# Four transposes of an expert step, laid one by one between the products of the last quarter of the down sums

### What is the reference?

```python
def swiglu(h, w_gate, w_up, w_down):
    return (jax.nn.silu(h @ w_gate) * (h @ w_up)) @ w_down

def moe_swiglu(h, w_router, w_gate, w_up, w_down):
    ...
    for e in range(N_EXPERTS):
        y = y + gates[:, e:e + 1].astype(t.dtype) * swiglu(t, w_gate[e], w_up[e], w_down[e])
```

### What does the change do?

From step 1 to step 54, the four transposes of step m are no longer one block behind the 24 down products of step m - 1. They lie in the last six of these: one behind the first product of each half and one behind the second. The wait for the gated values moves with them, to behind the first of the six. Steps 0 and 55 keep their blocks, as does the dense layer.

```diff
-            def down(l, i, step, bufs, t, cols, done, count, first=False, part_of=None):
+            def one_transpose(bufs, b):
+
+                return pe.transpose(ps[:, 2 * bufs, b * P:(b + 1) * P], hid[bufs][:, b * P:(b + 1) * P], ident)
+
+            def down(l, i, step, bufs, t, cols, done, count, first=False, part_of=None, laid_in=None):
...
                         pe.matmul(o, hhb, hi[:, b, c], start=(first and b == 0), stop=False, skip_group_check=True)
+                        if laid_in and b == blocks - 1:
+                            if not half:
+                                pe.wait_ge(h_ready, laid_in)
+                            one_transpose(1 - bufs, 2 * half)
                         pe.matmul(o, hhb, lo[:, b, c], start=False, stop=False, skip_group_check=True)
+                        if laid_in and b == blocks - 1:
+                            tr = one_transpose(1 - bufs, 2 * half + 1)
+                            if half:
+                                tr.then_inc(t_full, 2)
                         mm = pe.matmul(o, hlb, hi[:, b, c], start=False, stop=(b == blocks - 1), skip_group_check=True)
...
                     elif m:
-                        slot_down(m - 1)
-                        transposes(m % 2, FT, (DENSE_STEPS + m) * 2 + 2, 2)
+                        slot_down(m - 1, laid_in=(DENSE_STEPS + m) * 2 + 2)
```

More of the change, by code:

```diff
@@ L1118, in scatter, with slot_down @@
                                   start=True, stop=True).then_inc(e_full, 1)
-            def slot_down(m, part_of=None):
+            def slot_down(m, part_of=None, laid_in=None):
                 e, s = divmod(m, EXPERT_STEPS)
@@ L1128, in slot_down @@
                     pe.wait_ge(x_added, 4)
-                down(1, m % 2, step, m % 2, 0, FT, step * 2 + 2, 2, first=(s == 0), part_of=part_of)
+                down(1, m % 2, step, m % 2, 0, FT, step * 2 + 2, 2, first=(s == 0), part_of=part_of,
+                     laid_in=laid_in)
             def slots_path():
```

### What did one profiled run look like?

How to read it: one execution, slowest core, us unless ns; L and a number is a source line. 1 busy time by engine, 2 the same in 40 slices (tenths; PEclk the granted TensorE clock), 3 DMA queues, 4 the chain that set the end, 5 groups by cost and what they waited for, 6 DMA issues and landing times.

```text
span 1443.7 us, 16880 instructions
## 1 busy us (share of the span) xinstructions
PE 1421.5 (98%) x6622; PEld 1150.3 (80%) x6622; DVE 1119.5 (78%) x1277; ACT 935.8 (65%) x1234; POOL 82.5 (6%) x102
## 2 busy tenths in 40 slices
PE   7999999999999999999999999999999999999998
PEld 4885888886885778888888888888888888888886
DVE  3565455534566699989998998999999899898996
ACT  4544444424534588777777777777877777777773
POOL 2040000001031010000000000000000000000000
PEclk9999999999999999999999999999999999999999
DMA  9342565435142899999999999999999999999992
GB/s 354 112 143 106 205 234 196 153 136 199 59 151 82 325 394 389 379 385 391 367 379 388 369 378 392 371 373 389 374 372 385 388 364 376 394 379 362 398 377 90
DMA packets 180681, 435.26 MB, mean 301 GB/s; under 512 B 5557, under 2 KB 10357, under 8 KB 180469
## 3 DMA queue, kind: packets, MB, share of 16 engines
q1 hardware_dynamic: 177540, 423.11, 79.0%
q0 software_dynamic: 3056, 11.02, 1.9%
HBM read 428.33 MB, written 5.78 MB: 301 GB/s over the span
## 4 chain that ended last, share of the span: by engine, by line
PE 90%; DVE 4%; ACT 2%; POOL 1%; issue 1%; DMA 1%; SPq 0%; DVEq 0%; ACTq 0%
PE ps L1088 14%; PE ps L1090 14%; PE ps L1089 13%; PE ps L968 8%; PE ps L966 8%; PE ps L967 8%; PE ps L690 4%; PE ps L814 4%; PE ps L942 3%; PE ps L944 3%; PE ps L943 3%; DVE unit_rounded L1921 2%; PE ps L951 2%; PE ps L686 1%; PE ps L688 1%
## 5 line engine op out<-in xcount | busy, mean ns | idle before, releaser
L1921 DVE TENSOR_TENSOR unit_rounded<-wmem,unit_rounded 128x1024 fp32r<-128x1024 f32 (+1 forms) x744 | 854.1, 1210 | 77.5 <-ACT unit_rounded L1381 77.1
L1381 ACT ACTIVATE unit_rounded<-wmem 128x1024 fp32r<-128x1024 f32 (+1 forms) x744 | 719.7, 1043 | 119.8 <-PE ps L1090 59.6
L966 PE MATMUL ps<-unit_rounded,vbuf_rounded 128*128 128x512 f32 x528 | 205.7, 390 | 0.0
L968 PE MATMUL ps<-unit_rounded,stage_rounded 128*128 128x512 f32 x528 | 205.6, 389 | 0.0
L967 PE MATMUL ps<-unit_rounded,vbuf_rounded 128*128 128x512 f32 x528 | 205.4, 389 | 0.0
L1088 PE MATMUL ps<-unit_rounded,qkT_rounded 128*128 128x512 f32 x448 | 177.6, 396 | 0.8 <-DVE qkT_rounded L2084 0.8
L1088 PE MATMUL ps<-unit_rounded,hT_rounded 128*128 128x512 f32 x448 | 177.4, 396 | 0.0
L1090 PE MATMUL ps<-unit_rounded,qkT_rounded 128*128 128x512 f32 x448 | 174.8, 390 | 0.0
L1090 PE MATMUL ps<-unit_rounded,hT_rounded 128*128 128x512 f32 x448 | 174.8, 390 | 0.0
L1089 PE MATMUL ps<-unit_rounded,hT_rounded 128*128 128x512 f32 x448 | 174.5, 389 | 0.0
L1089 PE MATMUL ps<-unit_rounded,qkT_rounded 128*128 128x512 f32 x448 | 174.5, 389 | 0.0
(11 more groups left out here) (239 smaller groups left out, 1526.3 us busy)
## 6 DMA issues: line engine op xcount, KB each, us to landing
wmem<-in_w_exp_gate_dram SPq DMA_DIRECT2D x56, 2048.0 KB, 9.5
wmem<-in_w_exp_up_dram SPq DMA_DIRECT2D x56, 2048.0 KB, 10.0
wmem<-in_w_exp_down_dram SPq DMA_DIRECT2D x56, 2048.0 KB, 9.9
wmem<-in_w_in_dram SPq DMA_DIRECT2D x4, 3072.0 KB, 17.4
wmem<-in_w_ff_up_dram SPq DMA_DIRECT2D x5, 2048.0 KB, 8.9
wmem<-in_w_ff_gate_dram SPq DMA_DIRECT2D x5, 2048.0 KB, 9.1
wmem<-in_w_ff_down_dram SPq DMA_DIRECT2D x5, 2048.0 KB, 7.7
wmem<-in_w_out_dram SPq DMA_DIRECT2D x4, 2048.0 KB, 7.9
```

Of the source, the lines that this page charges most:

```text
L966: pe.matmul(o, hhb, hi[:, b, c], start=(first and b == 0), stop=False, skip_group_check=True)
L968: mm = pe.matmul(o, hlb, hi[:, b, c], start=False, stop=(b == blocks - 1), skip_group_check=True)
L1381: act.activation(quarter_r(HIGH[l][0 if last else kind], q, cols), quarter(SETS[l][i][kind], q, cols), ACT.Copy).then_inc(hi_ready[kind], 1)
L1921: dve.tensor_tensor(quarter_r(u, q, cols), quarter(u, q, cols), quarter_r(HIGH[l][0 if last else kind], q, cols), ALU.subtract).then_inc(l ...
```

### How fast was the old version?

| | |
|---|---|
| median of 3 runs | 1444.79 us |
| the profiled execution | 1445.59 us, its span 1443.7 us |
| TensorE, products | 1421.5 us busy (98%) |
| TensorE, weight loads | 1150.3 us (80%) |
| VectorE | 1119.5 us (78%) |
| ScalarE | 935.8 us (65%) |

### What did the forecast say?

The prediction took TensorE to bound the expert steps, with nothing won or lost per step from single transposes and 1.1 us lost once in step 1: 1444.8 + 1.1 = 1446 us, range 1442 to 1451.

### What happened to the run time?

The kernel needs nearly the same time, 0.22% more.

The changed kernel takes 1447.88 us (median of 9 runs, 1447.08 to 1449.37), the kernel before 1444.76 us beside it (9 runs, 1443.34 to 1445.74). The ratio is 1.0022 with a 95% interval of 1.0012 to 1.0031: slower by 3.1 us, 1.7 to 4.5 us. The profiled execution took 1447.81 us, its span is 1446.0 us, 2.3 us over the span before.

What follows compares the result with a forecast made beforehand.

Steps and rivals of the forecast that it cites:

- TensorE bounds the expert steps, and that its sum decides: Expert steps: TensorE runs from down products through transposes into gate products without idle time, 1003.25 to 1005.54 us; VectorE and ScalarE wait.
- a transpose costs the same 0.11 us alone as in a block: TensorE, per expert step: four transposes cost 0.44 us in a block and four times 0.11 us singly, so no change.
- The rival: Wide products' streams hide half of each single transpose's 0.11 us, 4 x 0.05 us in 54 steps: 1434 us; chance of faster 0.2.
- the values come early enough in all steps but step 1: Gated values, needed 1.14 us earlier, are still ready in time; the tightest later step has 1.46 us to spare.
- step 1 loses 1.1 us, once: Step 1, already waiting 1.21 us for gated values: five down products now fall behind the wait, about 1.1 us lost once.

### Why was the prediction right in its direction, and too small?

The prediction said 1446 us, 1.1 us over the kernel before, in a range of 1442 to 1451 us; measured were 1447.88 us, 3.1 us over (1.7 to 4.5). It gave 0.52 to a time within 0.2% of the kernel before and 0.28 to a slower one; the 0.22% measured lie just in the second, with an interval (0.12 to 0.31%) that reaches into the first. The main cause of the slowdown is the wait of step 1, the one of the changed steps in which TensorE had already waited for the gated values. With step 1's transposes put back in their block, and all other steps laid singly, the kernel took 1445.49 us, 1.0002 of the kernel before (0.9993 to 1.0011); with step 1 alone laid singly it took 1447.34 us, 1.0018 (1.0009 to 1.0027). The two parts, 0.6 and 2.5 us, add up to the 3.1 us of the change, as far as their intervals tell.

**That TensorE bounds the expert steps, and that its sum decides: right.** After step 1 nothing is made up until step 55. With step 1 alone laid singly and its wait filled with other products, TensorE still stands 1.14 us behind the kernel before at step 55.

**That a transpose costs the same 0.11 us alone as in a block: nearly right.** The prediction read it from the starts around one block: 0.23 us into it, 0.11 from one to the next, 0.11 out of it. Laid singly they cost 0.015 us more per step, 0.76 us from step 2 to step 54 (883.96 instead of 883.20 us), which the prediction rounded to nothing. With the block moved whole to the early place these steps took 883.19 us, so the extra is that of being single, not of being early. The rival, that wide products hide half of each transpose and the kernel takes 1434 us, is refuted by the same numbers. The Trainium skill, on the page TensorE: Matmul & The Clock Gate, section LDWEIGHTS, gives a weight load's time in ns as its columns divided by 1.2, by which 128 columns take an estimated 107 ns. The 0.11 us between the starts of neighbouring transposes here is of that size, though the records of the single loads last 0.14 us; that a transpose waits for its load is not shown by any run here.

**That the values come early enough in all steps but step 1: right.** No other laid step waits in the trace after. The tightest, with 1.46 us to spare before, still had 0.53 us (values ready at 680.32, first transpose at 680.85).

**That step 1 loses 1.1 us, once: the term that was mis-sized.** The five down products that lie behind the wait now, and lay ahead of it before, do cost 1.14 us. But the wait itself grew from 1.21 to 2.33 us, and the prediction took time without work to cost only itself. With step 1 alone laid singly the loss was 2.5 us and not 1.1. In the executions profiled with step 1 alone laid singly, and with the whole block moved early, the granted clock fell from 1.00 to 0.50 after this wait, that is from 2.4 to 1.2 GHz, for about 3.4 us; the products came every 0.43 us instead of 0.23, which cost 1.6 us more. On the same chip a mean clock of 0.998 or 0.997 came in 17 of 22 runs with the wait of 2.33 us and in none of 11 with the wait of 1.20 us that the block of step 1 has. With ten needless products in place of the wait the clock stayed at 1.00 and the 1.6 us were gone (18.50 us from step 1's transposes to step 2's, instead of 20.10), though on another chip, where the empty wait was not run. The Trainium skill, on the same page, in Part 1, says that the clock is gated down by default and that activity releases it; the traces agree as far as they go, since with the idle time filled the clock stayed up.

**What follows for the sum.** The profiled execution of the change kept its clock and lost 1.14 + 0.76 - 0.2 (the last wait, shorter) = 1.7 us up to step 55. So even without a fall of the clock the sum missed the 0.76 us of the single transposes, and the 1.7 us lie at the lower end of the measured interval. What makes up the rest of the 3.1 us is not shown. In some executions it will be the clock: two of nine have a mean clock of 0.998 and are the slowest (1449.23 and 1449.37 us); four have 0.999, which can also come from the end of an execution, where TensorE is idle and its clock falls too. But three have 1.000, though a fall of 3.4 us would take 0.0012 off the mean, and they took 1447.08, 1447.15 and 1447.68 us, 2.3 to 2.9 us over the kernel before; there the scatter of the start (some 3 us between executions) and of the output store (0.9 us) is all that is left to name. With its wait filled the change took 1446.55 us, 1.0009 (1.0000 to 1.0018) of the kernel before, which agrees with 1.7 us, but that interval overlaps with the change's.

### What carries over to other kernels?

To judge whether small instructions gain by lying between large ones, read the distances of starts at the edges of the block: into it, inside it, out of it. If the way out costs as much as a step inside, spreading the block hides nothing, as here. A wait that is moved ahead of other work on the bounding engine turns that work into lost time wherever the wait still ends late, so look at the one step that already waits, often the first; and count not only the wait's length, but what the clock does after it.

### What was not expected of the hardware?

An idle stretch of TensorE of 2.33 us was followed by half the granted clock for about 3.4 us in some executions, and not in others: with the same wait, the profiled execution of the change stayed at 1.00. On one chip the wait of 1.21 us of the kernel before rarely came with a low mean clock (one run of 27 at 0.998); with 2.33 us and step 1 alone it was 9 of 11 at 0.998 or 0.997, with the block moved early 8 of 11 at 0.998. Why the change itself shows it less often (2 of 9) with the same wait is open; its runs belong to another set. Where it happened, the fall did not come with the idle time but 0.8 to 0.9 us after TensorE was at work again (509.61 to about 510.4 us with step 1 alone, 512.76 to about 513.6 us with the block moved early), so the slow products stand in rows whose own waits look harmless.
